# Three gate tiles of latent attention moved among its last heads, and half of the rope turning moved to a later head

**Profile.** One profiled execution on the slowest core, in us unless ns is written; L12 is line 12 of the kernel. 1 busy time (PEld: TensorE's weight loads), 2 busy tenths in 40 slices (PEclk: granted clock), 3 DMA queues, 4 the chain that ended last, 5 costly groups with the idle time before them and its releaser, 6 DMA issues.

```text
span 1395.8 us, 16722 instructions
## 1 busy us (share of the span) xinstructions
PE 1340.8 (96%) x6170; PEld 1090.9 (78%) x6170; DVE 649.7 (47%) x1029; ACT 538.4 (39%) x893; POOL 553.0 (40%) x247
## 2 busy tenths in 40 slices
PE   7999999999999999999899999979899999999997
PEld 5888888887788777877788778877678888888886
DVE  7998547133643466565234853566642222221001
ACT  5233333233232555656533334664332322222112
POOL 4446444443353422214644443162344444444441
PEclk9999999999999999999999999998999999999999
DMA  4233322324132421322222346431222332222231
GB/s 154 88 106 119 99 91 91 106 91 150 61 121 69 143 61 46 98 54 76 91 91 97 114 151 160 107 113 55 82 91 90 96 100 90 90 95 86 92 102 64
DMA packets 40587, 135.42 MB, mean 97 GB/s; under 512 B 5936, under 2 KB 5936, under 8 KB 40016
## 3 DMA queue, kind: packets, MB, share of 16 engines
q1 hardware_dynamic: 38800, 126.18, 28.8%
q10 hardware_dynamic: 1728, 8.44, 1.6%
HBM read 117.76 MB, written 6.29 MB: 89 GB/s over the span
## 4 chain that ended last, share of the span: by engine, by line
PE 85%; DVE 5%; ACT 4%; issue 3%; POOL 1%; DMA 1%; SPq 0%; DVEq 0%; ACTq 0%; POOLq 0%
PE bank L1347 27%; PE bank L1349 27%; PE bank L1348 27%; PE bank L1486 1%; DVE prob_t L1101 1%; ACT f_prob L639 1%; PE bank L1476 1%; POOL w_lo L448 1%; PE bank L1475 1%; DVE pool_sqsum L877 1%; PE bank L1371 0%; DMA x<-x_in 0%; ACT w_hi L495 0%; DVE ffn_xg L867 0%; DVE y_out L1329 0%
## 5 line engine op out<-in xcount | busy, mean ns | idle before, releaser
L448 POOL TENSOR_TENSOR w_lo<-raw,w_hi 128x1024 fp32r<-128x1024 f32 x209 | 513.9, 2460 | 782.7 <-ACT w_hi L495 782.6
L495 ACT ACTIVATE w_hi<-raw 128x1024 fp32r<-128x1024 f32 x209 | 220.4, 1055 | 428.5 <-PE bank L1349 384.6
L1347 PE MATMUL bank<-ffn_xg,w_hi 128*128 128x512 f32 x352 | 141.0, 400 | 5.1 <-DVE ffn_xg L867 5.1
L1348 PE MATMUL bank<-ffn_xg,w_hi 128*128 128x512 f32 x352 | 140.2, 398 | 0.0
L1349 PE MATMUL bank<-ffn_xg,w_lo 128*128 128x512 f32 x352 | 140.2, 398 | 0.0
L1347 PE MATMUL bank<-pool_xg,w_hi 128*128 128x512 f32 x256 | 103.2, 403 | 9.2 <-DVE pool_xg L867 9.2
L1348 PE MATMUL bank<-pool_xg,w_hi 128*128 128x512 f32 x256 | 102.6, 401 | 0.0
L1349 PE MATMUL bank<-pool_xg,w_lo 128*128 128x512 f32 x256 | 102.5, 400 | 0.0
L1347 PE MATMUL bank<-y_hi,w_hi 128*128 128x512 f32 x256 | 101.5, 397 | 0.0
L1348 PE MATMUL bank<-y_lo,w_hi 128*128 128x512 f32 x256 | 101.5, 396 | 0.0
L1349 PE MATMUL bank<-y_hi,w_lo 128*128 128x512 f32 x256 | 101.5, 396 | 0.0
(11 more groups left out here) (327 smaller groups left out, 2815.8 us busy)
## 6 DMA issues: line engine op xcount, KB each, us to landing
raw<-stream SPq DMA_DIRECT2D x209, 512.0 KB, 3.4
spill<-x ACTq DMA_DIRECT2D x2, 2048.0 KB, 6.5
rope_q<-turned_hl SPq DMA_DIRECT2D x64, 64.0 KB, 2.5
stacked<-fq SPq DMA_DIRECT2D x24, 128.0 KB
stacked<-fk SPq DMA_DIRECT2D x24, 128.0 KB
x<-x_in SPq DMA_DIRECT2D x4, 512.0 KB, 6.6
x<-spill ACTq DMA_DIRECT2D x1, 2048.0 KB, 7.7
x<-spill SPq DMA_DIRECT2D x1, 2048.0 KB, 8.3
```

Source lines behind the costliest of these rows:

```text
L448: pool.tensor_tensor(w_lo[:, j % RING, :], raw[:, j % RAW, :], plain(w_hi[:, j % RING, :]), ALU.subtract).then_inc(tile_lo, 1)
L495: act.activation(w_hi[:, t % RING, :], raw[:, t % RAW, :], ACT.Copy).then_inc(tile_hi, 1)
L1347: pe.matmul(target, a_hi, b_hi, start=start, stop=False)
L1348: pe.matmul(target, a_hi, b_lo, start=False, stop=False)
```

**Timings so far.**

- median of three runs: 1400.99 us
- the profiled execution's own time: 1397.48 us
- its span in the profile: 1395.8 us
- TensorE busy: 1340.8 us (96%)
- VectorE / ScalarE / GpSimd busy: 649.7 / 538.4 / 553.0 us
- chain that ended last, TensorE's share: 85%
- mean granted TensorE clock: 0.987 of full
- transfers of the turned rows, each: 64 KB, 2.5 us from issue to landing
- weight tile loads, each: 512 KB, 3.4 us from issue to landing

**Computes.**

```
proj = rmsnorm(x, norm_g) @ w_in
q_lat, kv_lat, k_rope, z = split(proj, [384, 640, 704])    # z: 16 x 128 wide, the gate
q = (rmsnorm(q_lat, q_norm_g) @ w_q_b).reshape(B, S, 16, 192)
q_nope, q_rope = q[..., :128], q[..., 128:]
kv = (rmsnorm(kv_lat, kv_norm_g) @ w_kv_b).reshape(B, S, 16, 256)
k_nope, v = kv[..., :128], kv[..., 128:]
q_rope = apply_rope(q_rope, cos, sin)     # t1*cos - t2*sin, t2*cos + t1*sin
k_rope = apply_rope(k_rope, cos, sin)     # one for all heads
o = causal_mla_attention(q_nope, q_rope, k_nope, k_rope, v)
x = x + (o.reshape(B, S, 2048) * silu(z)) @ w_out
```

**Change tried.** The last three of the 16 gate tiles are no longer projected with the others, but one each behind the weighted sums of heads 12, 13 and 14. Their input, which other tensors overwrite in the meantime, is stored to memory (4 MB) and read back in four transfers. GpSimd's low parts of the output stage are interleaved with the tiles in a new order. For groups 1 to 3 ScalarE copies the second rope half out of PSUM, and VectorE turns it two passes of the head loop after the one that projects it, with the cutting into parts (`turn_split`, `turned_low`) moved from the second to the third pass of the group. The norm semaphores of four stages become two shared ones, counted on.

```diff
+ZN = PC - 3
-EARLY = LC + 1 + PC - 3
+EARLY = LC + 1 + ZN - 3
...
+        def by_scalar(u):
+
+            return u[0] == "rope" and u[1] > 0 and u[2] == 1
...
+            load(0, TILE["heads"] + 5 * GROUPS)
+            sp.wait_ge(mla.scores, 3 * 12)
+            sp.wait_ge(zx_spilled, 32)
+            sp.wait_ge(rope_q_in, 256 * GROUPS)
+            for i in range(3):
+                reload(i)
+            load(0, TILE["heads"] + 5 * GROUPS + 1)
+            sp.wait_ge(tile_used, group_tile(GROUPS - 1, GH) + 1)
+            reload(3)
...
@@ ScalarE, prepare_tile
+                    elif by_scalar((kind, g, k)):
+                        wait_unit(act, (kind, g, k))
+                        if g > 1:
+                            act.wait_ge(turned, 2 * g)
+                        act.activation(rope_2[:], bank[UNIT_BANK[UNIT[(kind, g, k)]]][:], ACT.Copy).then_inc(rope_copied, 1)
...
@@ ScalarE, before the heads
+                if u == 1:
+                    act.wait_ge(norm["mla"].xg_lo, norm["mla"].chunks + DC)
+                    for i, part in enumerate((mla_xg_hi, mla_xg_lo)):
+                        act.dma_start(xg_spill[:, :, i, :], plain(part[:])).then_inc(zx_spilled, 16)
...
@@ ScalarE, head loop
                 if g < GROUPS:
-                    if j == 1:
+                    if j == 2:
                         turn_split(g)
                     prepare(g, j)
-                elif h == 12:
+                elif h < HEADS - 1:
+                    split_tile("mla_late", 0, h - 12)
+                else:
                     split_tile("mla_out", 0, 0)
-
-                for k in {12: range(0, 4), 13: range(4, 8), 14: (8, 9), 15: range(10, 14)}.get(h, ()):
+                if h > 12:
+                    n = h - 13 + ZN
+                    act.wait_ge(mla_evac, LC + 1 + n + 1)
+                    act.activation(z[:, n, :], z[:, n, :], ACT.Silu).then_inc(mz_silu, 1)
+                    if h + 2 < HEADS:
+                        settle(act.activation(inv_sum[:, h % 2, 0:1], ones[:, 0:1], ACT.Exp))
+
+                for k in {12: range(0, 4), 13: range(4, 8), 15: range(8, 14)}.get(h, ()):
                     y_high(k, PC)
...
@@ VectorE, turn_half
-                source = bank[UNIT_BANK[UNIT[u]]][:]
-                wait_unit(dve, u)
+                if by_scalar(u):
+                    source = rope_2[:]
+                    dve.wait_ge(rope_copied, g)
+                else:
+                    source = bank[UNIT_BANK[UNIT[u]]][:]
+                    wait_unit(dve, u)
...
@@ VectorE, prepare and head loop
+                if j == 0:
+                    unit_low(("k", g, 0))
+                    turn_half(g, 0)
+                    return
...
+                if g < GROUPS and j == 2:
+                    turn_half(g, 1)
                 dve.wait_ge(mla.weighted, h + 1)
                 dve.wait_ge(mz_silu, h + 1)
                 dve.tensor_tensor(z[:, h, :], bank[5][:], z[:, h, :], ALU.mult).then_inc(mla.out, 1)
                 if g < GROUPS:
-                    if j == 1:
+                    prepare(g, j)
+                    if j == 2:
                         turned_low(g)
-                    prepare(g, j)
+                elif h < HEADS - 1:
+                    n = h - 12
+                    dve.wait_ge(tile_used, TILE["mla_late"] + n + 1)
+                    dve.tensor_tensor(z[:, ZN + n, :], bank[6 + n % 2][:], inv[:], ALU.mult).then_inc(mla_evac, 1)
...
@@ TensorE
+            def late_gate(n):
+                t = TILE["mla_late"] + n
+                wait_tile(0, t)
+                pe.wait_ge(zx_back, 16 * len(ZX_PARTS))
...
+                for k in range(DC):
+                    i, c = ZX_AT[k]
+                    last = three(bank[6 + n % 2][:], *wblock(t, k), zx[i][:, c, 0, :], zx[i][:, c, 1, :], k == 0, k == DC - 1)
+                last.then_inc(tile_used, 1)
...
                 weigh_mla(h)
                 if g < GROUPS:
                     prepare(g, j)
+                elif h < HEADS - 1:
+                    late_gate(h - 12)
```

More of the change, by code:

```diff
@@ L71 @@
 N_COLUMNS = sum(n for _, n in COLUMN_SIZES)
-TILE_SIZES = (("pool_u", PC), ("pool_z", PC), ("pool_group", PC * PG // 8), ("pool_out", PC), ("mla_in", LC + 1 + PC + 1),
-              ("heads", 5 * GROUPS - 1), ("mla_out", PC), ("mix_qk", 9), ("mix_v", 4), ("mix_z", 8),
+TILE_SIZES = (("pool_u", PC), ("pool_z", PC), ("pool_group", PC * PG // 8), ("pool_out", PC), ("mla_in", LC + 1 + ZN + 1),
+              ("heads", 5 * GROUPS - 1), ("mla_late", PC - ZN), ("mla_out", PC), ("mix_qk", 9), ("mix_v", 4), ("mix_z", 8),
               ("mix_out", DC), ("ffn_up", 2 * FC), ("ffn_down", FC))
@@ L93 @@
 CHUNKS_OF = {"k": KC, "q": QC, "rope": QC}
+ZX_PARTS = ((108, 3), (143, 3), (72, 1), (64, 1))
+ZX_AT = [(i, c) for i, (_, n) in enumerate(ZX_PARTS) for c in range(n)]
 def unit_place(kind, j):
@@ L135, with __init__ @@
 class NormSemaphores:
-    def __init__(self, sem, stage, before, common):
-        self.before = before
-        self.mean, self.prepared, self.inv = common
+    def __init__(self, sem, stage, before, chunks, common):
+        self.before, self.chunks = before, chunks
+        self.mean, self.prepared, self.inv, self.xg_hi, self.xg_lo = common
         self.x_ready = sem(f"{stage}_x_ready") if stage != "pool" else None
-        self.xg_hi = sem(f"{stage}_xg_hi")
-        self.xg_lo = sem(f"{stage}_xg_lo")
         self.squared = sem(f"{stage}_squared")
@@ L157, in __init__, with build @@
         self.out = sem(f"{kind}_out")
-def build(nc, x_in, stream, columns, counts_in, positions, rows_in, w_s, spill, out):
+def build(nc, x_in, stream, columns, counts_in, positions, rows_in, w_s, spill, xg_spill, out):
     f32, f32r, i32 = mybir.dt.float32, mybir.dt.float32r, mybir.dt.int32
@@ L238, in build @@
         rope_q = place(112, "rope_q", [P, 2, GH, S], f32r)
+        zx = [place(at, f"zx_{i}", [P, n, 2, S], f32r) for i, (at, n) in enumerate(ZX_PARTS)]
         prob = place(128, "prob", [P, ROW[NB]])
@@ L241, in build @@
         turned_1, turned_2 = place(72, "turned_1", [P, S]), place(74, "turned_2", [P, S])
-        rope_t = place(143, "rope_t", [P, S])
+        rope_t, rope_2 = place(143, "rope_t", [P, S]), place(108, "rope_2", [P, S])
         turned_hi, turned_lo = (place(145 + 4 * i, f"turned_hl_{i}", [P, 2, S], f32r) for i in range(2))
@@ L290, in build @@
         x_loaded = [sem(f"x_loaded_{i}") for i in range(4)]
-        common = sem("norm_mean"), sem("norm_prepared"), sem("norm_inv")
-        norm = {n: NormSemaphores(sem, n, before, common)
-                for n, before in (("pool", 0), ("mla", 1), ("mix", 2), ("ffn", 4))}
+        common = sem("norm_mean"), sem("norm_prepared"), sem("norm_inv"), sem("xg_hi_done"), sem("xg_lo_done")
+        norm = {n: NormSemaphores(sem, n, before, DC * i, common)
+                for i, (n, before) in enumerate((("pool", 0), ("mla", 1), ("mix", 2), ("ffn", 4)))}
         steps = sem("dve_steps")
@@ L313, in build @@
         x_spilled, x_back = sem("x_spilled"), sem("x_back")
+        zx_spilled, zx_back = sem("zx_spilled"), sem("zx_back")
         unit_done, unit_hi, unit_evac = sem("unit_done"), sem("unit_hi"), sem("unit_evac")
         turned, turned_hi_done, turned_lo_done, rope_q_in = sem("turned"), sem("turned_hi_done"), sem("turned_lo_done"), sem("rope_q_in")
+        rope_copied = sem("rope_copied")
         mla, fox = HeadSemaphores(sem, "mla_head"), HeadSemaphores(sem, "fox_head")
@@ L355, in wait_unit, with evacuated @@
                 engine.wait_ge(unit_done, sum(not ends_tile(o) for o in UNITS[:UNIT[u] + 1]))
+        def by_scalar(u):
+            return u[0] == "rope" and u[1] > 0 and u[2] == 1
+        def evacuated(u):
+            return sum(not by_scalar(o) for o in UNITS[:UNIT[u] + 1])
         def hi_units(u):
@@ L392, in rope_rows, with reload @@
                                      plain(source[HALF * h:HALF * h + HALF, i, :])).then_inc(rope_q_in, 16)
+            def reload(i):
+                first, n = ZX_AT.index((i, 0)), ZX_PARTS[i][1]
+                sp.dma_start(plain(zx[i][:]), xg_spill[:, first:first + n, :, :]).then_inc(zx_back, 16)
             for turn, j in sweep(sp, TILE["heads"]):
@@ L416, in stack_head @@
                     sp.dma_start(slot[at:at + 2, which, :], plain(c_parts[h:h + 1, part:part + 2, :])).then_inc(head_stacked[h % 2], 16)
-            for turn, j in sweep(sp, TILE["mix_z"] + 3, first=TILE["heads"] + 5 * GROUPS):
+            for turn, j in sweep(sp, TILE["mix_z"] + 3, first=TILE["heads"] + 5 * GROUPS + 2):
                 load(turn, j)
@@ L449, in low_tiles @@
                                        ALU.subtract).then_inc(tile_lo, 1)
[L451 to L457, removed]
+            low_tiles(TILE["mla_out"] + 1)
+            first = TILE["mla_out"] + 1
+            for n, chunks in enumerate((range(0, 4), range(4, 8), range(8, 10), range(10, PC))):
+                if n:
```

(65 more changed lines are left out.)

**Outcome.** Run time went up by 4.2%.

The kernel after takes 1458.75 us (median of four runs, 1457.45 to 1459.72) against 1399.0 us for the kernel before in the same comparison. The ratio is 1.0419 with a 95% interval of 1.0395 to 1.0444: slower by 4.2%. The spans of the profiled executions are 1458.0 and 1395.8 us, so 62.2 us are to be found.

What follows compares the result with a forecast made beforehand. The prediction took TensorE, in order, to wait once per group for the next group's rope rows. Waits +59, clock +3, first turnings -5 and filled idle time -5 gave +52, less overlap +49: 1450 us, range 1433 to 1464.

Steps and rivals of the forecast that it cites:

- The chain: Between VectorE's late turning and next group's scores: copies, high rows, weight tile, q, remainders, low rows in program order, 20.6 us.
- The way through the weight load: In the chain: weight tile behind the high rows, 0.6 us to issue, 3.4 to land, split by ScalarE before the q copy.
- The turned remainders: In the chain on VectorE, after q's remainder and before the low rows: 1.3 us.
- The landing of the rows: End of the chain: the low rows take 2 us to land after their 4.95 us of issue.
- Three waits of 19 to 20 us, +59: Latent heads: TensorE stands 19 to 20 us for rope rows in each of three groups, about +59 us.
- the slack: Before the change, rope rows land near 519.7 us, some 2 to 3 us before head 4's scores need them.
- The clock, +3: After each of the three waits, a short drop of TensorE's granted clock may follow, +3 us in all.
- The first turning's wait, -5: Given back: about 1.7 us of waiting at each group's first turning, -5 us.
- The idle time among the last heads, -5: Last four heads: 7 us of idle TensorE time filled by 72 matmuls of three moved gate tiles, about -5 us.
- The reload off the path: Reloading the moved gate tiles' 4 MB input lies off the path; no time was added for it.
- overlap: Taken off the sum of the terms: a little overlap, bringing +52 us to +49.
- The way named as the strongest to the other side: Rope rows ready before head 4's scores, chain beside TensorE's work: about 1390 us; chance of faster 0.06.

**Why the prediction was right, and which terms were off.**

The main cause of the 4.2% is the moment at which VectorE turns the second rope half. The turned rows of a group of four heads are read by the first scores of that group. The change starts the turning about when the pass before those scores ends its normalising, so that everything between turning and scores, formerly hidden behind more than a pass of TensorE's work, becomes a wait. TensorE stood for 20.23, 20.83 and 20.15 us ahead of the scores of heads 4, 8 and 12: 61.2 us in all. With the late turning alone put into the kernel before, and all gate tiles where they were, the kernel took 1460.18 us and waited 61.5 us there; with the gate tiles moved and the turning left as before it took 1398.47 us against 1399.89.

Point by point:

- **The chain, forecast as 20.6 us from the end of the turning to the landed rows.** Right. From 502.65 us, when the last turning operation ends, to 523.58, when the scores begin, it took 20.9 us. The pieces were: the high copies done at 503.84; eight high rows issued until 508.82; the weight tile issued at 508.86 and in use at 512.44; the split, the q copy and VectorE's remainder of q until 514.70; the turned remainders until 517.07; eight low rows issued until 522.03; 1.55 us until the scores start.
- **The way through the weight load.** Right, and shown by altering SyncE's order alone: with the rows put one load later, so that ScalarE's tile is no longer behind them, the waits shrank by 7.4 us each on average and the kernel took 1433.74 us.
- **The turned remainders, taken as 1.3 us.** They took 2.45 us for two operations; one of them took 1.85 us where the other took 0.68. GpSimd's operation on the weight tile ran beside it (513.57 to 515.92), because the late tile sets off both at once. So this term was 1.15 us too small. The landing of the rows, taken as 2 us, took 1.55, and the weight tile, taken as 4.0 us from its issue to its use, took 3.6: the forecast chain came out right to 0.3 us partly because these errors offset each other.
- **Three waits of 19 to 20 us, +59.** Measured: +61.2. The forecast took the moment at which the scores were due from VectorE's first peak behind them (523.20 us); they began at 521.38 us in the kernel before. So by its own landing time of 519.7 us the slack was 1.7 us and not 2 to 3, and rows at 541.6 us, as it had them, mean a wait of 20.2 us.
- **The clock, +3.** Mis-sized. The granted clock is 0.50, that is 1.2 of 2.4 GHz, from 523 to 529 us, with TensorE busy for 5.42 of the 6 us. Estimated from the busy time and the granted clock of such stretches, about 3 us were lost behind each of the first two waits and 2 behind the third (0.65 over 672 to 678 us). The wait for v brought a fourth drop (0.79 over 688 to 696 us), 1.6 us. Before, two such drops (0.79 over 552 to 560 and over 606 to 614 us) lost 1.7 us each. The difference is about +6, and TensorE's busy time, for the same 6170 matmuls, grew by 5.8 us. The Trainium skill (TensorE: Matmul & The Clock Gate, What's actually happening) says that the default state is throttled and that activity releases it; the rows agree.
- **The first turning's wait, -5.** Right: 1.74 us of waiting once per group (5.2 in all) are gone. With the turning moved by one pass instead of two, and the gate tiles late, there was a new wait of 2.5 us per group, and the kernel took 1402.55 us, 0.28% more than before and 4.1 us more than with the gate tiles alone: the idea has no gain even without the late rows.
- **The idle time among the last heads, -5.** This step failed for the whole kernel. Filling it does bring the output stage 5.0 us nearer, as the kernel with the gate tiles alone shows. But that stage then takes 3.1 us more, 2.6 of them at the pace of GpSimd's low parts (1.24 us for each chunk against 0.70), and the kernel was the same within its interval (ratio 0.9992, 0.9976 to 1.0008).
- **The reload off the path.** Wrong by 2.4 us. The 4 MB go out on the queue of the weight tiles. A tile issued at 673.61 us, right behind three parts of the reload, took 14.19 us to land where 3.3 is the median, and TensorE waited 2.38 us for v (L1046). In the kernel with the gate tiles alone the tile was issued about 3 us behind the reload (at 615.16 us), landed after 10.63 us, and TensorE's wait for v was 0.17 us. With the rope rows one load later in SyncE's order, the tile went out right behind the reload too, landed after 12.4 us, and TensorE did not wait for v. The late landing costs time only where it outlasts the slack there.

The sum of what the traces show: 61.2 for the three waits; the other waits among the heads and at the output stage fall from 14.2 to 7.2, so -7.0; the clock +6; from the start of the output stage to the end it takes 722.5 us instead of 718.6, of which 1.3 is already among the waits, so +2.6. These rough terms come to 63 us, against the 62.2 by which the profiled span grew.

The forecast of 1450 us was 9 us low. The terms missed by more, all to the same side: some 2 us in the three waits together, 3 in the clock, 2.4 in the reload, 3.9 in the output stage and later, and 3 that were taken off for overlap, of which no trace shows anything. That the total missed by only 9 is partly luck: the forecast started from 1401 us, 2 us above the kernel before in the comparison, and the medians lie 2.5 us closer together than the two profiled spans. The way named as the strongest to the other side, that the rows would be there in time, did not occur.

The late landing behind the reload, from the chain that ended last in the kernel after (start, duration, what), down to the matmul that waited 2.38 us:

```profile
673.61 14.19 DMA raw<-stream
687.83 1.06 ACT w_hi L528
689.40 0.70 DVE v L1046
690.14 0.80 PE bank L1416
```

**What to carry to other kernels.**

When work is moved to a later pass because an engine is free there, start from the reader: list every step between the moved work and its consumer in program order, the transfers' issue time included, and set the sum against the time left. Sixteen small transfers issued by one engine are 10 us here, and a queue that they share with weight loads ties the loads to the moved work as well. Filling idle time near the end of a stage is worth only what the next stage can take: look at which engine sets its pace.

**What the runs showed of the hardware.**

- A batch of eight transfers of 64 KB, from SBUF to SBUF, keeps SyncE's queue for 4.95 us, 0.62 us each, while one lands in 2.0 us (median). A weight tile has the same 512 KB in one transfer and kept the queue for 0.58 us: the number of transfers, not the bytes, set this part of the chain.
- A VectorE subtraction with both operands in SBUF took 1.85 us instead of 0.68 beside GpSimd's operation; the remainder of q just before, with one operand in PSUM, took its usual 0.69 us beside the same operation. The Trainium skill (SBUF — State Buffer, Who interferes with whom) says that a VectorE instruction with two SBUF inputs contends with a GpSimd instruction that reads SBUF, and that one with at most one such input does not, outside two modes of VectorE; both rows agree.
- A weight tile of 512 KB queued right behind 3.5 MB of reloads on the same issuing engine landed after 14.19 us instead of 3.3 (12.4 us in the run with SyncE's order altered).
